# Two query units loaded ahead, two norm rows made by TensorE, and packed blocks for tile 0's lower scan levels

**Trace summary.** The page is one execution under the profiler, slowest core; times in us unless marked ns, Lnnn a source line. Parts: engine busy times, 40 slices in busy tenths (PEclk is TensorE's granted clock), DMA queues, the critical chain, the costliest instruction groups (busy, mean ns, idle before and its releaser), DMA issues.

```text
span 1522.2 us, 18317 instructions
## 1 busy us (share of the span) xinstructions
PE 1242.7 (82%) x6500; PEld 882.5 (58%) x6500; DVE 891.5 (59%) x1787; ACT 491.1 (32%) x1217; POOL 292.3 (19%) x295
## 2 busy tenths in 40 slices
PE   7999888898898777745677456777899998899997
PEld 4887556464453336635653342554688975757775
DVE  1865646867789946579988887654412625501003
ACT  3103424323233324234453661311222233612114
POOL 0111013344433343123321322222000000000000
PEclk9999999999999997977888677899999999999999
DMA  9993049999999999999999989999978565368884
GB/s 380 367 333 106 2 152 426 427 427 426 427 426 426 427 420 375 425 425 396 399 422 409 407 327 418 403 425 425 395 278 296 199 243 189 112 229 289 298 305 177
DMA packets 71989, 511.51 MB, mean 336 GB/s; under 512 B 8144, under 2 KB 8288, under 8 KB 10976
## 3 DMA queue, kind: packets, MB, share of 16 engines
q0 software_dynamic: 40400, 290.46, 46.4%
q1 hardware_dynamic: 30640, 216.78, 37.7%
q10 hardware_dynamic: 864, 3.15, 0.6%
HBM read 509.30 MB, written 1.05 MB: 335 GB/s over the span
## 4 chain that ended last, share of the span: by engine, by line
PE 46%; DMA 24%; DVE 16%; issue 9%; ACT 4%; POOL 1%; SPq 0%; DVEq 0%; ACTq 0%; POOLq 0%
DMA arena<-in_experts,arena 12%; DMA ring<-in_weights 10%; PE bank L1087 9%; PE bank L1097 5%; PE bank L1153 5%; PE bank L1061 5%; PE bank L1117 4%; DVE arena L2122 3%; PE bank L778 3%; PE bank L766 3%; PE bank L1018 2%; DVE arena L2129 2%; PE bank L945 1%; DMA junk<-in_experts,arena 1%; PE bank L1202 1%
## 5 line engine op out<-in xcount | busy, mean ns | idle before, releaser
L1061 PE MATMUL bank<-arena,diag 128*128 128x512 f32 x512 | 242.2, 625 | 38.6 <-ACT diag L1552 38.5
L1087 PEld LDWEIGHTS bank<-act_t,ring 128*128 128x128 f32 x2048 | 243.5, 198 | 45.5 <-issue 37.8
L1087 PE MATMUL bank<-act_t,ring 128*128 128x128 f32 x2048 | 247.9, 282 | 26.6 <-DMA ring<-in_weights 17.0
L1061 PEld LDWEIGHTS bank<-arena,diag 128*128 128x128 f32 x512 | 98.2, 199 | 168.7 <-issue 106.8
L2122 DVE SCALAR_TENSOR_TENSOR arena<-arena,bank 128x1024 f32<-128x1024 f32 x128 | 153.8, 1219 | 68.8 <-DMA arena<-in_experts,arena 67.6
L672 POOL DMA_INDIRECT arena<-in_experts,arena x128 | 130.0, 1015 | 295.8 <-PE bank L1061 176.1
L2129 DVE SCALAR_TENSOR_TENSOR arena<-arena,bank 128x1024 f32<-128x1024 f32 x110 | 133.7, 1216 | 82.2 <-DMA arena<-in_experts,arena 81.8
L698 POOL DMA_INDIRECT arena<-in_experts,arena x110 | 116.0, 1055 | 325.1 <-DVE arena L2141 288.3
L1097 PE MATMUL bank<-ring,act_t 128*128 128x256 f32 x704 | 160.3, 387 | 12.7 <-DMA ring<-in_weights 10.2
L1097 PEld LDWEIGHTS bank<-ring,act_t 128*128 128x128 f32 x704 | 134.9, 194 | 36.1 <-issue 8.6
L2141 DVE SCALAR_TENSOR_TENSOR arena<-arena 128x1024 f32<-128x1024 f32 x109 | 139.5, 1280 | 3.8 <-ACT arena L1572 3.5
(11 more groups left out here) (301 smaller groups left out, 1636.6 us busy)
## 6 DMA issues: line engine op xcount, KB each, us to landing
ring<-in_weights SPq DMA_DIRECT2D x202, 1024.0 KB, 7.3
arena<-in_ada_weights POOLq DMA_DIRECT2D x16, 1024.0 KB, 7.5
arena<-in_experts,arena POOLq DMA_INDIRECT x238, 15.2
row<-in_rows_in ACTq DMA_DIRECT2D x5, 512.0 KB, 4.8
arena<-in_rpb POOLq DMA_DIRECT2D x4, 512.0 KB, 13.5
res<-in_x SPq DMA_DIRECT2D x1, 1024.0 KB, 9.4
arena<-in_ctx_in SPq DMA_DIRECT2D x1, 1024.0 KB, 8.3
arena<-in_keys_in POOLq DMA_DIRECT2D x1, 1024.0 KB, 8.7
```

What stands on the lines that cost most here:

```text
L1061: last = mm(bank(j), diag[:, k % 4, :], bufs[k % N_BUF][:, D + half * 512:D + half * 512 + 512], start=(k == 0), stop=(k == SLOTS - 1))
L1087: last = mm(b[:, at + m * P:at + m * P + P], w[:, c, m * P:m * P + P], act_t[:, c, t * P:t * P + P], start=(c == 0), stop=(c == C - 1))
```

**Timings so far.**

| what | value |
|---|---|
| median of three runs (range) | 1527.93 us (1526.48 to 1533.12) |
| the profiled execution, its time | 1524.0 us |
| its span in the profile | 1522.2 us |
| TensorE busy | 1242.7 us (82%) |
| VectorE busy | 891.5 us (59%) |
| DMA bytes and mean rate | 511.51 MB, 336 GB/s |
| weight units | 202 of 1024 KB |
| fetches of expert rows | 238 recorded issues |
| norm rows (`row`) | 5 of 512 KB, 4.8 us each to land |

**Task.**

```python
def peer(...):                                     # tail of the first block, 128 tokens at a time
    q = (xb @ w_q).reshape(tb, 8, 2, 128)          # 8 heads: the "query units", 1 MB of w_q each
    s = einsum('thpd,hpnd->thpn', q, sub_keys)     # "key"
    ...                                            # top 16 of 16 x 16 candidates per head
    u_e, v_e = u[experts], v[experts]              # 128 rows of 2 x 1024 per token
    a = gelu(einsum('td,thkd->thk', xb, u_e))
    return einsum('thk,thkd->td', g * a, v_e)

def step(S, inp):                                  # hgrn2_mixer
    decay = exp(where(causal, b_t - b_s, -inf))
    A = einsum('bhtk,bhsk,bhtsk->bhts', qj, kj, decay)
    ...

h = h + rms_norm(merged @ w_out, norm_post_mix)    # gain of 1,024, the same for all tokens
h = h + rms_norm(ff, norm_post_mlp)
```

**Change tried.** Query units 0 and 1 leave the ring and stay in fetch buffers 8 and 9 (before, only unit 4 stayed, in other memory). The three are issued right behind the last `w_out` unit, ahead of the next ring unit. Query (1, tile 1) moves from inside tile 0's expert loop to ahead of it, query (3, 0) moves ahead of the turning of tile 1, and VectorE takes one half of that turning. The fetches into buffers 8 and 9 wait for the queries that read them. The `w_out` buffers are passed on at the next matmul of any kind. The rows `post_mix` and `post_mlp` of tile 0 are no longer loaded: their 128-row columns are broadcast and multiplied with the identity, and ScalarE copies the result into `row`. In tile 0's levels 0 to 4 and the diagonal, four 32 by 32 diagonal blocks of each head are multiplied instead of 128 by 128; VectorE copies the masked part of 128x256 into `pack`, and ScalarE places `pack` into A at the end. Tile 1's levels are unchanged.

```diff
-STAY = (4,)
-EARLY_QUERIES = ((0, 0), (1, 0), (2, 0), (3, 0), (0, 1))
-QUERY_AFTER = {1: (1, 1), 4: (4, 0), ...
+STAY = (0, 1, 4)
+EARLY_QUERIES = ((0, 0), (1, 0), (2, 0), (3, 0), (0, 1), (1, 1))
+QUERY_AFTER = {4: (4, 0), ...
...
-        stay_at = {4: flat_junk}
+        stay_at = {0: bufs[8], 1: bufs[9], 4: flat_junk}
+        STAY_BUF = {8: (0, 1), 9: (1, 1)}
...
-                if i == STAY_AT:
-                    sp.wait_ge(weighted_ready, N_ADA)
-                    sp.wait_ge(root, ROOT_AT[1, 1])
-                    for k in STAY:
-                        stay(k)
+                    if i * RING + s == STAY_BEHIND:
+                        sp.wait_ge(weighted_ready, N_ADA)
+                        sp.wait_ge(root, ROOT_AT[1, 1])
+                        for k in STAY:
+                            stay(k)
...
+                if k in STAY_BUF:
+                    is_filled(pool, JOB["wq", *STAY_BUF[k]])
...
             tile_query(2, 0)
+            tile_query(3, 0)
             h2_turn(1)
-            tile_query(3, 0)
             tile_key(2, 0)
             tile_key(3, 0)
...
             tile_query(0, 1)
+            tile_query(1, 1)
...
+            def gain_row(r, name):
+                for half in range(2):
+                    j = JOB["row", r] + half
+                    b = open_job(j)
+                    for m in range(4):
+                        last = mm(b[:, m * P:m * P + P], col(name, 4 * half + m).broadcast_to([P, P]), ident,
+                                  start=True, stop=True)
+                    last.then_inc(filled[bank_of[j]], 1)
...
+                    if is_packed(t, n):
+                        j = JOB["level", t, n]
+                        b = open_job(j)
+                        lhs, rhs = (own.hk, own.hq) if n == 7 else (x, x)
+                        for h in range(HG_H):
+                            for z in range(4):
+                                few = slice(32 * z, 32 * z + 32)
+                                last = mm(b[few, h * 32:h * 32 + 32], lhs[:, h, few], rhs[:, h, few], start=True, stop=True)
+                        last.then_inc(filled[bank_of[j]], 1)
+                        continue
...
-                    next_row(1)
+                    take_gain(1)
...
+                if t == 0:
+                    is_emptied(act, JOB["level", 0, 7])
+                    for z in range(4):
+                        few = slice(32 * z, 32 * z + 32)
+                        last = fn(own.ad[few, :, few], own.pack[few, :, :], ACT.Copy)
+                    last.then_inc(pack_placed, 1)
...
+                if is_packed(t, n):
+                    j = JOB["level", t, n]
+                    mask = level_pack[:, n, :] if n < 7 else fold.bitcast(I32)
+                    if n:
+                        is_emptied(dve, JOB["level", t, n - 1 if n < 7 else 4])
+                    is_filled(dve, j)
+                    v.copy_predicated(own.pack, mask.unsqueeze(1).broadcast_to([P, HG_H, 32]),
+                                      bank(j)[:, 0:HG_H * 32].rearrange("p (h t) -> p h t", h=HG_H)).then_inc(emptied[bank_of[j]], 1)
+                    return
```

More of the change, by code:

```diff
@@ L45 @@
 RANK_STEPS = 10
-STAY = (4,)
-EARLY_QUERIES = ((0, 0), (1, 0), (2, 0), (3, 0), (0, 1))
-QUERY_AFTER = {1: (1, 1), 4: (4, 0), 8: (5, 0), 12: (2, 1), 15: (6, 0), 18: (7, 0),
+STAY = (0, 1, 4)
+EARLY_QUERIES = ((0, 0), (1, 0), (2, 0), (3, 0), (0, 1), (1, 1))
+QUERY_AFTER = {4: (4, 0), 8: (5, 0), 12: (2, 1), 15: (6, 0), 18: (7, 0),
                22: (3, 1), 26: (4, 1), 30: (5, 1), 34: (6, 1), 38: (7, 1)}
 QUERIES = EARLY_QUERIES + tuple(QUERY_AFTER.values())
-KEY_AFTER = {2: (0, 1), **{g + 4: q for g, q in QUERY_AFTER.items()}}
-QUERY_TAKEN_AFTER = {0: (0, 1), **{g + 3: q for g, q in QUERY_AFTER.items()}}
+KEY_AFTER = {2: (0, 1), 3: (1, 1), **{g + 4: q for g, q in QUERY_AFTER.items()}}
+QUERY_TAKEN_AFTER = {0: (0, 1), 1: (1, 1), **{g + 3: q for g, q in QUERY_AFTER.items()}}
 KEY_TAKEN_AFTER = {g + 2: q for g, q in KEY_AFTER.items()}
@@ L61 @@
 NEG = -1e30
-LEVELS = 7
+LEVELS = 5
 QUADRANTS = {5: ((slice(0, 32), slice(32, 64)), (slice(64, 96), slice(96, 128))), 6: ((slice(0, 64), slice(64, 128)),)}
@@ L91 @@
 N_UNITS = _n
-STAY_AT = (UNITS["w_out"] + 3) // RING
-LOOP_FROM = STAY_AT + 1
+STAY_BEHIND = UNITS["w_out"] + 3
+LOOP_FROM = STAY_BEHIND // RING + 1
 ADA_ROW = 8
@@ L103 @@
 for _name, _count in (("ada_b", 48), ("norm1_g", 8), ("norm2_g", 8), ("c", 8), ("c_ctx", 8),
-                      ("pool_scale", 4), ("pre_mix", 8), ("pre_mlp", 8), ("lb_logits", 16)):
+                      ("pool_scale", 4), ("pre_mix", 8), ("pre_mlp", 8), ("lb_logits", 16),
+                      ("post_mix", 8), ("post_mlp", 8)):
     COLS[_name] = (_n, _count)
@@ L113 @@
 for _name, _count in (("causal", P), ("cmp_add", 2 * CMP), ("cmp_keep", 2 * CMP), ("rope_cos", T),
-                      ("rope_sin", T), ("rope_swap", P), ("level_mask", LEVELS * P), ("scan_keep", T)):
+                      ("rope_sin", T), ("rope_swap", P), ("level_mask", LEVELS * P), ("level_pack", LEVELS * 32),
+                      ("scan_keep", P)):
     CONST2[_name] = (_n, _count)
@@ L160, in constants @@
     put("level_mask", masks)
-    put("scan_keep", np.tile((np.arange(T) % 64 != 0).astype(np.float32), (P, 1)))
+    put("level_pack", np.stack([masks[32 * z:32 * z + 32, :, 32 * z:32 * z + 32] for z in range(4)]).reshape(P, LEVELS, 32))
+    put("scan_keep", np.tile((np.arange(P) % 64 != 0).astype(np.float32), (P, 1)))
     band = np.zeros((4, T, T), np.float32)
@@ L325, in __init__ @@
                     self.ax = a.take(HG_H, P)
+                else:
+                    self.pack = a.take(HG_H, 32)
                 self.end = a.at
@@ L409, in build @@
         level_ready = sem("level_ready")
+        pack_placed = sem("pack_placed")
         ovar = sem("ovar")
@@ L472, in build @@
         jobs(("h2_t", 0), 2), jobs(("wq", 0, 0), 1), jobs(("key", 0, 0), 1), jobs(("wq", 1, 0), 1)
-        jobs(("key", 1, 0), 1), jobs(("wq", 2, 0), 1), jobs(("h2_t", 1), 2), jobs(("wq", 3, 0), 1)
-        jobs(("key", 2, 0), 1), jobs(("key", 3, 0), 1), jobs(("wq", 0, 1), 1)
+        jobs(("key", 1, 0), 1), jobs(("wq", 2, 0), 1), jobs(("wq", 3, 0), 1), jobs(("h2_t", 1), 2)
+        jobs(("key", 2, 0), 1), jobs(("key", 3, 0), 1), jobs(("wq", 0, 1), 1), jobs(("wq", 1, 1), 1)
         for g in range(SLOTS // GROUP):
@@ L481, in build, with is_packed, level_banks @@
         jobs("gate2", 2, (2, 3)), jobs(("x_nat", 1), 2, (0, 1))
+        def is_packed(t, n):
+            return t == 0 and n not in QUADRANTS
+        def level_banks(t, n):
+            return 1 if is_packed(t, n) else 2
         GB_AT = ((1, 2), (2, 5))
@@ L486, in build @@
             low, high = (LOW, HIGH) if t else ((2, 3, 4, 5), (6, 7))
+            if t == 0:
+                jobs(("row", 1), 2, low)
             jobs(("u_t", t), 2, low), jobs(("hqf", t), 4, low)
@@ L493, in build @@
                     jobs(("nsa", t, n // 2), 1, low)
-                jobs(("level", t, n), 2, low)
+                jobs(("level", t, n), level_banks(t, n), low)
             if t:
@@ L505, in build @@
             jobs(("m_t", t), 2, low), jobs(("w_out2", t), 2, high), jobs(("ple", t), 2, high)
+            if t == 0:
+                jobs(("row", 2), 2, low)
             if t:
@@ L936, in na_values, with pass_used_up @@
                 last.then_inc(filled[bank_of[s]], 1)
+            used_up = []
+            def pass_used_up(ins):
+                if used_up:
+                    ins.then_inc(passed[used_up.pop() % RING], 1)
             def out_unit(t, k):
@@ L947, in out_unit @@
                                   start=(k == 0 and r == 0), stop=(k == 3 and r == 1))
-                        if r == 0 and half == 0 and (t == 0) == (k == 0):
+                        if r == 0 and half == 0 and t == 0 and k == 0:
                             pass_previous(last, u)
+                        elif r == 0 and half == 0:
+                            pass_used_up(last)
                         if k == 3 and r == 1:
                             last.then_inc(filled[bank_of[j]], 1)
+                if t:
+                    used_up.append(u)
             OUT_AT = {1: 0, 3: 1, 6: 2, 7: 3}
@@ L977, in h2_turn @@
                         last = nc.tensor.transpose(b[:, m * P:m * P + P], hat_of_tile[t][:, at:at + P], ident)
+                        if m == 0:
+                            pass_used_up(last)
                     last.then_inc(filled[bank_of[j]], 1)
@@ L1004, in x_nat @@
                 x_nat_half(t, 1)
[L1006 to L1010, removed]
             def tile_query(k, t):
@@ L1043, in _ @@
             out_unit(1, 3)
-            used_up.append(UNITS["w_out"] + 3)
             tile_key(1, 0)
@@ L1175, in second_block @@
                 of_act = lambda i: act_t[:, i, now]
+                if t == 0:
+                    gain_row(1, "post_mix")
                 pe.wait_ge(hat_ready, HAT_AT["u", t])
```

(47 more changed lines are left out.)

**Forecast.** DMA was taken to bound the kernel from the first fetch of expert rows on. Queries 10, rows 2 and packed levels 4 make 16 us, taken as 15 off: 1513 us, range 1502 to 1524.

**After the run.** Change in run time: -0.48%.

The kernel after took 1520.14 us (median of 15 runs, 1515.13 to 1526.22) against 1527.76 us before (15 runs): ratio 0.9952, 95% interval 0.9938 to 0.9967, that is 7.3 us faster (5.0 to 9.5).

A forecast was written before the change was run, and what follows sets the result against it.

The forecast's parts named there:

- The kernel is bound by DMA from the first fetch on, and each us of lead counts: From the first fetch of expert rows on, DMA binds: 217 GB/s in the 15 us before 225 us, 422 right after.
- Bytes move after the change at the rate of before, 422 GB/s: In the saturated stretch, 422 GB/s prices bytes: about 2 MB more loaded early is 5 us, 1 MB spared 2.4 us.
- Queries ahead: 10 us: Before the first fetch: no waits for query units, fetches about 6 us earlier, 2 MB more weights loaded; 10 us off.
- Two rows less to load: 2 us: In the saturated stretch: two rows spare 1 MB of DMA, 2.4 us at 422 GB/s, counted as 2 us.
- Packed levels: 4 us: Tile 0's scan levels: copy from 1.35 to about 0.4 us, six times, 5 to 6 us of VectorE; 4 reach end.
- The way to slower: 32 small matmuls a level as dear as large ones: Tile 0's levels on TensorE: 144 more matmuls at about 0.125 us cost 18 us, ending at about 1531 us; slower 0.06.

**Why the prediction was half right.**

Some 15 us were forecast and 7.3 us came. The measured outcome is the sum of two things of opposite sign. The change as described is worth 13.0 us (9.6 to 16.4), and a side effect of it takes some 6 us back: a table on the chip grew by 16 columns, 64 bytes a partition, and every buffer allocated behind it moved by as much, those of the expert fetches among them. With the 16 columns moved behind all other tensors the whole change took 1514.24 us (ratio 0.9915 to before), with them in the table, as in the change, 1520.14 us (0.9952). The table's growth alone, put into the kernel before without anything else, made it slower by 0.52% (8.0 us), with 421 GB/s for 427 from 300 to 400 us, where DMA is always busy.

- *The kernel is bound by DMA from the first fetch on, and each us of lead counts.* This held. With the same shift of the buffers on both sides, loading the query units ahead brings the product of expert slot 40 forward by 11.1 us and that of slot 127, tile 0's last, by 11.2 us: the lead is kept through the full stretch.
- *Bytes move after the change at the rate of before, 422 GB/s.* This step failed, and it explains the missing half: the sum prices all bytes at the old rate and has no term for what the table's growth does to the fetch buffers. The fetches' packets of 8 KB went from 309 ns at the 90% mark to 319 ns, and the 87 fetches from slot 40 to slot 127 took 228.1 us instead of 224.5; the table's growth alone gives the same 228.2 us. The loss repeats as long as fetches last: with that growth alone the kernel is 0.2 us behind at slot 40, 4.0 us at slot 127 and, by the measured times, 8.0 us at the end. So it eats a lead that was won once.
- *Queries ahead: 10 us.* This held. The traces give the 11 us above; the times give 13 us (1522.17 us with the queries and the shift, 1535.27 us with the shift alone), with about 4 us of uncertainty. The fetches start 7 us earlier where 6 were expected, and about 4 MB more had been moved by then, where 2 MB were expected.
- *Two rows less to load: 2 us.* Not seen, and too small to be told from zero here. With and without the rows the query part measured ratios of 0.9967 and 0.9966, and the whole change without them 0.9942 beside 0.9952, with about 4 us of uncertainty in each comparison. Which wait takes up the spared 1 MB was not traced.
- *Packed levels: 4 us.* Neither confirmed nor refuted. The copy shrank as estimated (1.35 to 0.43 us). Taken out of the whole change the packing was worth about 2 us (1521.95 without it, 1520.14 with it), again with about 4 us of uncertainty. In the traces the stretch from VectorE's first product for the levels to the copy of the diagonal takes 92.0 us with it and 94.7 without. In two of the levels VectorE already waited for ScalarE's exponential, and that wait grew from 0.7 to 1.6 us, so 1.8 us of the spared time came back as waiting. Placing the blocks took ScalarE 1.7 us, where 1 us was expected.
- *The way to slower: 32 small matmuls a level as dear as large ones.* They were cheaper: the first level took 1.33 us for 3.53 us on TensorE. The price set on this way was itself too low by half, since it took each record of the trace for a matmul: the 32 small ones of a level leave 64 records.

A theory formed after the first traces, that the lead is simply given back in the DMA-bound stretch and the other parts are idle, fell when the packed levels alone and the rows alone, both with the table's growth, measured 5.5 and 10.7 us slower than before. Against the kernel with the growth alone, the first stands 2 us lower and the second 3 us higher, within the intervals.

That the whole change without the shift came to 13 us, near the forecast 15, does not confirm each term: of the three only the queries stand out from the noise.

**What to carry to other kernels.**

In a stretch that DMA fills, small losses of rate add up: 1.4% of it cost 6 to 8 us here, about half of what the whole change was worth. A small new tensor allocated ahead of the big buffers can cause such a loss by moving where they begin; put it behind them, and compare the saturated rate of the two traces before judging the rest of a change. When parts measured one by one add up to something else than the whole, look for what the builds share besides their parts. Time spared on an engine counts only as far as the next wait on it is not already there.

**What the runs showed of the hardware.**

Moving the destinations of the fetches by 64 bytes a partition, with sources and sizes the same, changed the saturated rate from 427 to 421 GB/s (with the table's growth alone, and back to 427 with the new columns behind all other tensors). Where a buffer begins goes with it in all ten traces: fetches into buffers on a multiple of 256 bytes (tile 0's and six of tile 1's before, the seventh after) had fewer packets over 309 ns than those that began 64 or 192 bytes past one; among tile 1's fetches 11% against 25% within the kernel before and 21% against 52% within the kernel after. The weight ring, 128 bytes past, had none from 300 to 500 us before. The Trainium skill, "DMA: Bandwidth & Descriptors", section "How a descriptor splits into AXI transactions", says that the first transaction of a descriptor that does not begin on a 256-byte boundary starts at the boundary below, and that the bytes ahead of the descriptor's start are fetched and not used. That start addresses matter agrees with these runs. Whether this rule is the cause is not shown: it speaks of fetching, while here only the destinations moved, and the ring at 128 bytes was not slow; no other shift was tried.
